# Two blocks on eight cores: value weights loaded in merged transfers, issued from two engines, with zero matmuls on TensorE ahead of the first data

## The edit

The value weights' loads are made in two transfers instead of four, one of the first block and one of the other three. The ones of chunk 0 are issued by ScalarE, as its first instructions; the rest stay on SyncE, and the second half of token chunk 0 now follows the first directly. VectorE zeroes a 128x128 float32 buffer, and TensorE multiplies it by itself eight times ahead of the value projection, into a PSUM bank that a later stage starts anew.

```diff
+WAKE = 8
...
+        idle = at("idle", 147, [P], F32)
...
+        def value_weights(eng, done, a, z):
+            cols = slice(P * a, P * z)
+            eng.dma_start(values[2][:, 0, a:z, :].rearrange("p k m -> p (k m)"), wall[B_V[0]][:, cols])\
+                .then_inc(sig(done), 16)
+            eng.dma_start(values[2][:, 1:PAIRS, a:z, :].rearrange("p n k m -> p n (k m)"),
+                          wall[B_V[1]:B_V[-1] + 1:B_V[2] - B_V[1], :, cols].rearrange("n p d -> p n d"))\
+                .then_inc(sig(done), 16)
...
-            def first_weights(k):
-                for p in range(PAIRS):
-                    sy.dma_start(values[2][:, p, k, :], wall[B_V[p]][:, P * k:P * k + P]).then_inc(sig(f"v_first{k}"), 16)
-            def value_weights(q):
-                for p in range(PAIRS):
-                    sy.dma_start(values[2][:, p, 2 * q:2 * q + 2, :].rearrange("p k m -> p (k m)"),
-                                 wall[B_V[p]][:, 2 * P * q:2 * P * q + 2 * P]).then_inc(sig(f"v_in{q}"), 16)
...
             tokens(0, slice(0, HALF))
-            first_weights(0)
             tokens(0, slice(HALF, S))
-            first_weights(1)
+            value_weights(sy, "v_first1", 1, 2)
             tokens(1)
-            value_weights(1)
+            value_weights(sy, "v_in1", 2, 4)
             tokens(2)
             tokens(3)
-            value_weights(2)
+            value_weights(sy, "v_in2", 4, 6)
             tokens(4)
             tokens(5)
-            value_weights(3)
+            value_weights(sy, "v_in3", 6, KC)
...
-                sc.wait_ge(sig(f"v_in{q}"), 16 * PAIRS)
+                sc.wait_ge(sig(f"v_in{q}"), 32)
...
-                sc.wait_ge(sig(f"v_first{k}"), 16 * PAIRS)
+                sc.wait_ge(sig(f"v_first{k}"), 32)
...
+            value_weights(sc, "v_first0", 0, 1)
             sc.preload_act_table_set("natural_log_exp_and_others")
...
+            ve.memset(idle[:, :], 0.0).then_inc(sig("idle_zero"), 1)
             ve.wait_ge(sig("vec_in"), 16)
...
+            pe.wait_ge(sig("idle_zero"), 1)
+            for _ in range(WAKE):
+                pe.matmul(bank("vtok", slice(0, P)), idle[:, :], idle[:, :], start=True, stop=True)
             for k in range(KC):
```

## What the kernel has to compute

```python
def rmsnorm(x, g):
    xf = x.astype(jnp.float32)
    y = xf * lax.rsqrt(jnp.mean(xf * xf, axis=-1, keepdims=True) + EPS)
    return (y * g.astype(jnp.float32)).astype(x.dtype)

h = rmsnorm(x, norm_g[l])                            # [1, 1024, 1024]
proj = jnp.einsum('bsd,de->bse', h, w_in[l])
(pool_v, pool_gate, sb_q, sb_k, sb_v, sb_gate,
 mem_q, mem_gate) = jnp.split(proj, split_points, axis=-1)   # sb_v: 512 wide
...
y_sb = stick_breaking_attention(heads(sb_q), heads(sb_k), heads(sb_v))
```

## Baseline

| what | before |
|---|---|
| time, median of 3 runs (lowest to highest) | 467.52 us (467.05 to 469.23) |
| profiled execution: time of its slowest core (its span) | 467.4 us, core 4 |
| spans of the eight cores | 465.9, 464.3, 464.4, 463.7, 467.4, 465.2, 465.9, 465.2 us |
| TensorE matmul busy | 451.2 us, 97% |
| ScalarE busy, VectorE busy | 226.8 us, 49%; 216.6 us, 46% |
| TensorE's waits: value projection for the first rounded weights | 7.3 us, once |
| TensorE's waits: value projection for rounded tokens | 2.3 us, two times |
| granted TensorE clock, all cores | 0.999 to 1.000 |

### One profiled run, no edit

How to read it: one execution, slowest core, us unless ns; L and a number is a source line. 1 busy time by engine, 2 the same in 40 slices (tenths; PEclk the granted TensorE clock), 3 DMA queues, 4 the chain that set the end, 5 groups by cost and what they waited for, 6 DMA issues and landing times.

```text
span 467.4 us, 7267 instructions; the slowest of 8 cores (463.7 to 467.4 us)
## 1 busy us (share of the span) xinstructions
PE 451.2 (97%) x2838; PEld 392.5 (84%) x2838; DVE 216.6 (46%) x405; ACT 226.8 (49%) x408; POOL 191.5 (41%) x118
## 2 busy tenths in 40 slices
PE   3899999999999999999999989999999999999997
PEld 2688878787788779778898989999999998788785
DVE  2587454345554466565646344333333221625322
ACT  4573662633425645886327755444444732335600
POOL 0004022312324105687723949988888710011300
DMA  6980463142013033312743745555555599962001
GB/s 151 246 284 9 135 179 137 46 134 91 0 49 133 0 91 97 88 48 68 206 134 92 224 149 186 185 191 183 188 183 182 178 297 335 339 197 89 0 2 45
DMA packets 22602, 65.13 MB, mean 139 GB/s; under 512 B 3244, under 2 KB 7468, under 8 KB 22568
## 3 DMA queue, kind: packets, MB, share of 16 engines
q1 hardware_dynamic: 22568, 64.67, 44.9%
HBM read 62.04 MB, written 0.52 MB: 134 GB/s over the span
## 4 chain that ended last, share of the span: by engine, by line
PE 87%; DMA 4%; DVE 3%; ACT 2%; SPq 1%; issue 1%; DVEq 0%
PE ps L1736 15%; PE ps L1737 14%; PE ps L1738 14%; PE ps L2208 9%; PE ps L2110 8%; PE ps L1764 3%; PE ps L1943 3%; PE ps L1969 3%; PE ps L1794 3%; PE ps L1780 3%; DMA xin<-in_x 2%; PE ps L2193 1%; PE ps L2277 1%; PE ps L1748 1%; DMA weights_in_b<-in_w 1%
## 5 line engine op out<-in xcount | busy, mean ns | idle before, releaser
L490 POOL TENSOR_TENSOR weights_a<-weights_in_a,weights_a 128x1024 fp32r<-128x1024 f32 x46 | 109.6, 2394 | 106.8 <-ACT weights_a L638 106.4
L1737 PE MATMUL ps<-xl,weights_a 128*128 128x258 f32 (+3 forms) x376 | 111.5, 297 | 0.0
L1737 PEld LDWEIGHTS ps<-xl,weights_a 128*128 128x128 f32 x376 | 71.1, 189 | 1.5
L1736 PE MATMUL ps<-xh,weights_a 128*128 128x258 f32 (+3 forms) x216 | 68.7, 318 | 0.0
L1738 PE MATMUL ps<-xh,weights_a 128*128 128x258 f32 (+3 forms) x216 | 66.3, 307 | 0.0
L638 ACT ACTIVATE weights_a<-weights_in_a 128x1024 fp32r<-128x1024 f32 x46 | 48.2, 1055 | 24.4 <-DMA weights_in_a<-in_w 24.4
L1736 PE MATMUL ps<-xl,weights_a 128*128 128x258 f32 (+1 forms) x176 | 49.9, 283 | 1.3 <-DVE xl L1532 1.3
L1738 PE MATMUL ps<-xl,weights_a 128*128 128x258 f32 (+1 forms) x176 | 49.5, 281 | 0.0
L1160 DVE TENSOR_TENSOR split_a<-ps,split_a 128x512 fp32r<-128x512 f32 (+1 forms) x32 | 21.0, 655 | 56.3 <-ACT split_a L657 56.3
L1736 PEld LDWEIGHTS ps<-xh,weights_a 128*128 128x128 f32 x216 | 40.7, 188 | 7.1 <-issue 5.6
L2110 PE MATMUL ps<-weights_a,xh 128*128 128x512 f32 x128 | 35.3, 404 | 9.7 <-ACT weights_a L769 7.3
(11 more groups left out here) (279 smaller groups left out, 951.6 us busy)
## 6 DMA issues: line engine op xcount, KB each, us to landing
weights_in_a<-in_w SPq DMA_DIRECT2D x70, 512.0 KB, 4.0
weights_in_b<-in_w SPq DMA_DIRECT2D x20, 512.0 KB, 3.7
weights_in_c<-in_w SPq DMA_DIRECT2D x8, 512.0 KB, 9.4
xin<-in_x SPq DMA_DIRECT2D x7, 512.0 KB, 11.7
vback<-vtok SPq DMA_DIRECT2D x4, 448.0 KB, 3.5
weights_in_a<-in_w SPq DMA_DIRECT2D x12, 128.0 KB, 8.1
xs<-in_x SPq DMA_DIRECT2D x1, 1032.0 KB, 11.5
weights_in_e<-in_w SPq DMA_DIRECT2D x2, 512.0 KB, 13.0
```

Of the source, the lines that this page charges most:

```text
L490: pool.tensor_tensor(wlo[s][:, :, :], wraw[s][:, :, :], whf[s][:, :, :], ALU.subtract).then_inc(sig(f"w_lo{s}"), 1)
L1736: pe.matmul(dst, whi[s][:, k, :], a, start=(n == 0), stop=False)
L1737: pe.matmul(dst, whi[s][:, k, :], z, start=False, stop=False)
```

## Measured

Change in run time: -0.25%.

The changed kernel took 466.61 us in the median of 20 runs, the kernel before 467.66 us in 20 runs beside it. The ratio is 0.9975, with a 95% interval of 0.9964 to 0.9985: faster by a quarter of a per cent, 1.2 us (the two medians differ by 1.05 us). The forecast was 465.2 us, 2.3 us faster.

What follows compares the result with a forecast made beforehand. The prediction took the kernel, where the change acts, to be bound by its first loads: about 2.1 us of DMA idle time plus a little for fewer transfers, 467.5 - 2.3 = 465.2 us, range 462.6 to 467.6.

Steps and rivals of the forecast that it cites:

- The kernel is bound by its first loads, not by TensorE, and what counts is how much earlier chunk 2's tokens land: Value stage, core 4: TensorE stands behind the third token chunk's transfer, issued at 8.29 us and landed at 19.50.
- The gain of 2.3 us, summed up on the slowest core: Whole kernel: about 2.1 us of DMA idle time won, a little saved by fewer transfers, taken as 2.3 us.
- The DMA engines idle 4.1 us of the first 12, 2.1 of it can be won, and the busy part does not shrink: First three 4-us stretches: 4.1 us idle, the first 2 us or so remain; bytes and piece lengths stay.
- The tokens of chunk 2 are queued some 4 us earlier: SyncE's first loads: two issues instead of four, chunk 0's moved to ScalarE, queue the third token chunk some 4 us earlier.
- The zero matmuls add nothing, as waits for tokens hide the faster pace: Chunk 0 on TensorE: its pace should rise, but token waits before chunks 1 and 2 hide most; nothing added.
- ScalarE's two issues cost nothing: Start of ScalarE: the two issues fall in its wait for the first tokens, at no cost.
- An earlier start reaches the end nearly whole: Later stages: weights follow buffers that TensorE frees, so the 2.3 us should reach the end nearly whole.
- The rival, that two queues on the same DMA engines delay the tokens of chunks 1 and 2: First loads: two queues of short packets land these tokens about 2.5 us later, 470 us; slower by over 0.5% had chance 0.10.

## Afterwards

### Why the prediction got the direction and missed the size

The main cause of what was measured: the merged transfers take issues off SyncE, so the tokens of chunks 1 and 2 (counted from 0) are queued earlier (those of chunk 2 at 4.57 instead of 8.29 us on core 4), and TensorE's waits for them mostly go. The merged transfers alone, without zero matmuls and without ScalarE's issuing, cut the waits from 1.18 to 0.02 us in the mean of the cores, ended the value stage, the kernel's first, at 42.93 us against 44.22, and took 0.9981 of the time before (0.9966 to 0.9995); the whole change ended it at 42.88 us and took 0.9975. It is the earlier issue and not the smaller number of transfers that brings the tokens of chunk 2 sooner: they landed at 18.07 us in the mean before, at 15.64 with the merged transfers alone, and at 15.50 with four unmerged transfers of chunk 0's weights moved to ScalarE and nothing else changed. The gain is 1.2 us and no more because TensorE then runs with little or no break (0.41 us of waits in the mean) from its first value matmul, which starts no earlier: 7.38 us in the mean against 7.22.

Point by point:

- **The kernel is bound by its first loads, not by TensorE, and what counts is how much earlier chunk 2's tokens land.** This is the step that failed: the earlier landing was carried into the time at its full length. These tokens landed 2.9 us earlier in the mean (15.14 us against 18.07), and the value stage ended only 1.34 us earlier. From its first matmul to its last the stage ran 1.5 us shorter in the mean. In the kernels tried, the stage's 144 matmuls without waits take 34.5 to 35.7 us when chunk 0 starts at half pace (about 2.9 us for six matmuls, later 1.44), and the runs before were 35.4 to 38.3 us, so a core had between 0 and 2.9 us to win before TensorE itself bound it. Past that the start of the first matmul counts, and it was not in the sum at all. The limit could be read from the trace before: core 3 waited only 0.24 us and ran 35.41 us.
- **The gain of 2.3 us, summed up on the slowest core.** Mis-sized by the sample. Core 4 waited 2.34 us for tokens, more than any other (the others 0.24 to 1.86), and so the profiled execution was a late one: with the change the time lies 1.8 us above the slowest core's span (467.61 against 465.8), and by this estimate an execution with a span of 467.4 us takes about 469.2, where the median was 467.52. On core 4 itself the gain was larger than forecast, 4.03 us of stage and 4.5 us of span; but the time is that of the slowest core, which is now another one (core 6, whose first tokens landed at 7.67 us and which gained 0.1 us of span).
- **The DMA engines idle 4.1 us of the first 12, 2.1 of it can be won, and the busy part does not shrink.** The idle time was right on the core it was read from: shares of 0.50, 1.05 and 0.98 instead of 0.34, 0.77 and 0.86 leave about 2.1 us idle. But on that core the tokens of chunk 2 landed 5.4 us earlier (14.09 us against 19.50), more than the idle time won: from 12 to 20 us the engines, busy 0.95 to 1.01 of the time in both kernels, moved 309 and 322 GB/s where it had been 233 and 266. Why is not shown.
- **The tokens of chunk 2 are queued some 4 us earlier.** Right: 3.7 us on core 4.
- **The zero matmuls add nothing, as waits for tokens hide the faster pace.** The amount was right, the reason not. Without them the kernel took 0.997 of the time before, much as with them. The waits that were to hide them are mostly gone, and the half pace of chunk 0 is on the path. They add nothing because the row is over too soon: in seven of eight cores its records still take 421 ns each when it ends at 4.84 us, TensorE then idles 1.4 to 4.2 us, and in seven cores the first six value matmuls take about 2.9 us again. With twenty zero matmuls instead of eight the records went from 421 to 275 ns while the row ran, at 3.8 to 7.2 us, and the first six value matmuls took 1.6 to 2.0 us in seven cores (in the eighth a wait split them). The stage ended 1.0 us earlier in the mean, no more, as the longer row held the first value matmul back in four cores and token waits came back in half of the cores; the time of the whole kernel, 0.997 (0.9952 to 0.9988), can't tell that from nothing. The Trainium skill, "TensorE: Matmul & The Clock Gate", Part 1, says that the array's clock is low by default and is released by activity; the zero matmuls, 421 ns each at first and 275 ns later, agree.
- **ScalarE's two issues cost nothing.** Right in the time: with SyncE issuing them the kernel took 0.9965 of the time before (0.9948 to 0.9983). But they don't bring the first data either. Moving the four unmerged transfers of chunk 0's weights to ScalarE, and nothing else, took 0.9995 of the time (0.9982 to 1.0009): all token waits went, and the first matmul came 1.5 us later. The Trainium skill, "DMA: Bandwidth & Descriptors", section "Issuing engines are not separate DMA queues", says that issuing from several engines saves only the sequencer's time, as all transfers share the same 16 DMA engines; this run agrees, as the tokens of chunk 2 landed 2.6 us earlier while the rounding of chunk 0's weights began at 8.06 us in the mean instead of 6.53.
- **An earlier start reaches the end nearly whole.** Right in the mean of the cores: 1.34 us at the stage's end, 1.5 us in the span. On single cores it isn't: core 6's stage ended 1.16 us earlier and its span 0.1, as it lost 0.4 us right behind the stage and later waited 0.6 us for a low part that VectorE computes for the second block, a wait that five of the other cores had had before and it had not.
- **The rival, that two queues on the same DMA engines delay the tokens of chunks 1 and 2,** did not come: these landed 1.3 and 2.9 us earlier in the mean. What came later in some cores is chunk 0: the first value matmul of the latest core went from 7.50 to 9.05 us. That needs no second queue: with SyncE issuing everything it was 8.68 us, and 9.16 with the zero matmuls left out too. It has to do with what is queued behind: with all that lies behind chunk 0 held back until it had landed, the first start came 0.8 us earlier in the mean than with the change, the tokens of chunks 1 and 2 later, and the kernel took 1.0037 of the time before (1.0008 to 1.0065).

What stays open: what limits chunk 0's landing beyond those 0.8 us, why the DMA engines moved more in the later stretches, and whether a longer row of zero matmuls would show in the time of the slowest core with more runs.

### What to carry to other kernels

When a load is moved forward, work out the next limit before the sum is closed: the compute engine's first start plus its unbroken run is a floor that no earlier landing of later data lowers. Read the wait on all cores, not on the slowest core of one execution, since that one shows the worst sample of what the change repairs and another core can set the time afterwards. Read from the filler matmuls' own durations whether the pace has risen before they end: here eight were over too soon in seven of eight cores, and twenty reached full pace in all.

### What the runs showed of the hardware that was not expected

In one core the clock could be seen to rise and to fall again around the idle time behind the eight zero matmuls. Core 7's first clock entry in the trace is full speed, from 5.00 us, just behind their end; it falls at 8.41 us. Core 7 after, TensorE in the timeline, and then the stretches of that core (the column behind the engines' busy times is the granted clock):

```profile
7.05 1.20 PE L2112 MATMUL ps<-weights_a,xh 128*128 128x512 f32 x4 [2.21 <-ACT weights_a L769]
8.97 1.22 PE L2112 MATMUL ps<-weights_a,xh 128*128 128x512 f32 x2 [0.73 <-ACT xh L774]
9.99 2.40 PE L2112 MATMUL ps<-weights_a,xl 128*128 128x512 f32 x6
```

```profile
6.00:8.00 2.00, 0.95 (x4) 0.67 (x4) 1.35 (x2) 0.63 (x1) 0.00 (x0) 1.00 0.70 132
8.00:10.00 2.00, 1.27 (x5) 0.84 (x4) 0.75 (x1) 1.22 (x2) 0.00 (x0) 0.60 1.02 268
10.00:12.00 2.00, 2.00 (x7) 1.57 (x6) 0.69 (x1) 1.08 (x2) 0.00 (x0) 0.54 0.98 261
```

After 2.21 us of idling four matmuls run at full pace (1.20 us), and the next ones take twice as long, in stretches where the granted clock is 0.60 and 0.54, that is, mostly at the lower of its two levels, 1.2 GHz. In the kernel before, the same half pace (2.92 us for the first six matmuls of core 4, from 7.32 us) stands beside a granted clock of 1.00 for 4 to 12 us. That 1.00 is no measurement: the trace of core 4 has no clock entry at all, and in the other cores the first entry, full speed, lies at 11.05 to 13.57 us. Only the matmuls' durations show the pace there. And transfers that were issued earlier on a queue of their own landed later: four of 64 KB, issued by ScalarE from 0.74 to 2.60 us, let their rounding begin at 8.06 us in the mean, where SyncE's, issued from 1.65 to 3.50 us, let it begin at 6.53.
